# Moving the decode-state products of a hybrid decoder step to column groups and stacked high and low parts

### Which function is being tuned?

```python
def _hgrn2_chunked(q, k, v, logf, s0):
    '''S_t = diag(f_t) S_{t-1} + k_t outer v_t ; o_t = S_t^T q_t, in chunks.'''
    def step(S, blk):
        qb, kb, vb, gb = blk
        b = jnp.cumsum(gb, axis=2)
        ...
        o = (jnp.einsum('bhts,bhsv->bhtv', scores, vb)
             + jnp.einsum('bhtd,bhdv->bhtv', qb * jnp.exp(b), S))
        S = (jnp.exp(b_last[:, :, 0])[..., None] * S
             + jnp.einsum('bhsd,bhsv->bhdv', kb * jnp.exp(b_last - b), vb))
        return S, o
    S, o = lax.scan(step, s0, (qc, kc, vc, gc))

def _layer(x, s0, buf0, pos0, lb, norm_g, w_in, hgrn_norm_g, w_proj_a, w_pool, pool_scale, w_proj_b, w_out):
    h = _rmsnorm(x, norm_g)
    z = h @ w_in
    q, f, i, g_a, u, g_b, m_a, m_b = jnp.split(z, ...)
    ...
    o, s_new = _hgrn2_chunked(hd(qf), hd(kin), hd(i), hd(logf), s0)
    o = _rmsnorm(o, hgrn_norm_g) * jax.nn.silu(hd(g_a))
    y_a = o.reshape(B, T, W_A) @ w_proj_a
    ...
    out = x + (jax.nn.sigmoid(m_a) * y_a + jax.nn.sigmoid(m_b) * y_b) @ w_out
```

### What does the change do?

It acts on the last tile only, four times (once per head), and on the masks made at the start.

The old states' share of the output is taken in two steps. After the scores, the query columns (32 sample tokens) become the stationary operand, and the eight states are moved past them, 128 columns each, into four groups of 32 partitions of two regions of a PSUM bank; this gives every token against every state. ScalarE copies these 256 columns to SBUF, and two products with a constant 0/1 matrix (`sel`) pick and add, for each token, the row of its own state, at slot 4h+9.

The state update is one f32r product of 96 rows for each half, in place of an f32 product: the 96 rows are keys high, high, low against values high, low, high, stacked on partitions. VectorE makes both stacks, each by three instructions on 32 partitions, for each head. The masks for this are made by GpSimd behind a wait for the first tile's norm, and no longer ahead of tile 0.

```diff
@@ pe: small products @@
                         pe.matmul(B4[0:SAMPLE, PT:T], e2[:, PT:T], e1[:, PT:T], start=True,
                                   stop=True).then_inc(sc_done, 1)
+                        if last:
+                            sample_states(t, h)
                     if s == base + 8:
                         pe.wait_ge(ktm_made, nth(t, H, h))
                         pe.wait_ge(vtm_made, nth(t, H, h))
+                        if last:
+                            pe.wait_ge(so_made, h + 1)
...
             def sample_products(bank, v):
-                pe.matmul(bank[:], ktm[:, 3, :], v[:], start=True, stop=True).then_inc(p_done, 1)
+                pe.matmul(bank[:], ks[0:3 * SAMPLE], v[0:3 * SAMPLE], start=True, stop=True).then_inc(p_done, 1)
+
+            def sample_states(t, h):
+                pe.wait_ge(s0_landed[h % 2], 16 * (h // 2 + 1))
+                pe.wait_ge(vtm_made, nth(t, H, h))
+                for b in range(NB):
+                    r, j = divmod(b, 4)
+                    mm = pe.matmul(B6[j * CHUNK:(j + 1) * CHUNK, r * P:(r + 1) * P], q2[h % 2][:, PT:T],
+                                   s0[h % 2][:, b, :], start=True, stop=True)
+                mm.then_inc(so_done, 1)
@@ pe: outputs @@
                 if last:
-                    pe.wait_ge(s0_landed[h % 2], 16 * (h // 2 + 1))
-                    for b in range(NB):
-                        c = PT + b * NT
-                        mm = pe.matmul(B5[:, c:c + NT], s0[h % 2][:, b, :], q2[h % 2][:, c:c + NT],
-                                       start=False, stop=(b == NB - 1), skip_group_check=True)
+                    pe.wait_ge(smasks, SMASKS)
+                    for r in range(2):
+                        mm = pe.matmul(B5[:, PT:T], so[h // 2][:, r, :], sel[r][:].rearrange("p b n -> p (b n)"),
+                                       start=False, stop=(r == 1), skip_group_check=True)
@@ act: tile @@
+                        if s == 4 * h + 7 and last:
+                            act.wait_ge(so_done, h + 1)
+                            act.activation(so[h // 2][:], B6[:, 0:2 * P].rearrange("p (r v) -> p r v", v=P),
+                                           ACT.Copy).then_inc(so_made, 1)
@@ dve @@
+            def split_rows(out, src, made, value, places):
+                hi, lo = places
+                dve.tensor_copy(out[0:SAMPLE], src).then_inc(made, 1)
+                dve.tensor_copy(out[hi * SAMPLE:(hi + 1) * SAMPLE], src)
+                dve.wait_ge(made, value)
+                return dve.tensor_tensor(out[lo * SAMPLE:(lo + 1) * SAMPLE], src, out[0:SAMPLE].bitcast(F32),
+                                         ALU.subtract)
...
-                            dve.tensor_copy(ktm[0:SAMPLE, 3, :], B7[0:SAMPLE, 3 * P:4 * P]).then_inc(ktm_made, 1)
+                            rest = B7[0:SAMPLE, 3 * P:4 * P]
+                            if last:
+                                split_rows(ks, rest, split_k, h + 1, (1, 2)).then_inc(ktm_made, 1)
+                            else:
+                                dve.tensor_copy(ktm[0:SAMPLE, 3, :], rest).then_inc(ktm_made, 1)
                         if s == 4 * h + 6:
                             if last:
                                 dve.wait_ge(vtm_made, nth(t, H, h))
+                                v = vs[h // 2]
+                                split_rows(v, vtm[0:SAMPLE, 3, :], split_v, 2 * h + 1, (2, 1)).then_inc(split_v, 1)
+                                dve.wait_ge(split_v, 2 * h + 2)
+                                dve.wait_ge(smasks, SMASKS)
+                                n = 3 * SAMPLE
                                 for half in range(2):
                                     dve.tensor_tensor(
-                                        vms[half][0:SAMPLE], vtm[0:SAMPLE, 3:4, :].broadcast_to([SAMPLE, 4, P]),
-                                        bmask[0:SAMPLE, 4 * half:4 * half + 4].unsqueeze(2).broadcast_to([SAMPLE, 4, P]),
+                                        vms[half][0:n], v[0:n].bitcast(F32).unsqueeze(1).broadcast_to([n, 4, P]),
+                                        bmask[0:n, 4 * half:4 * half + 4].unsqueeze(2).broadcast_to([n, 4, P]),
                                         ALU.mult).then_inc(vms_made, 1)
@@ pool: masks @@
+            pool.wait_ge(xrs_made, 1)
+            for j in range(3):
+                m = bmask[j * SAMPLE:(j + 1) * SAMPLE]
+                sample_step(pool.affine_select(out=m, in_=m, ...))
+                sample_step(pool.affine_select(out=m, in_=m, ...))
+            for r in range(2):
+                sample_step(pool.memset(sel[r][:], 0.0))
+                sample_step(pool.affine_select(out=sel[r][:], in_=sel[r][:], ..., fill=1.0, ...))
```

More of the change, by code:

```diff
@@ L100 @@
                                 + [(s + 0.5, 4 + g) for s, g in MIX_SLOT.items()])]
-MASKS = 26
+MASKS = 24
+SMASKS = 10
 ZEROED = 9
@@ L209, in step_kernel @@
         snew = [put(f"snew{i}", [NB, P], F32, at) for i, at in enumerate((r3 + 4 * B, xr_at + 4 * NB * P))]
-        ktm = put("ktm", [4, P])
+        ktm_at = region(4 * 4 * P)
+        ktm = put("ktm", [4, P], F32, ktm_at)
+        ks = put("ks", [P], F32R, ktm_at + 3 * 4 * P)
+        so_at = [r3 + 7 * B, xr_at + 2 * 4 * NB * P]
+        so = [put(f"so{i}", [2, P], F32, at) for i, at in enumerate(so_at)]
+        vs = [put(f"vs{i}", [P], F32R, at + 2 * 4 * P) for i, at in enumerate(so_at)]
         vtm = put("vtm", [4, P])
         vms_at = region(2 * 4 * 4 * P)
-        vms = [put(f"vms{i}", [4, P], F32, vms_at + 4 * 4 * P * i) for i in range(2)]
+        vms = [put(f"vms{i}", [4, P], F32R, vms_at + 4 * 4 * P * i) for i in range(2)]
         xrs0 = put("xrs0", [T], F32, vms_at)
@@ L247, in step_kernel @@
         bmask = pad("bmask", [NB])
+        sel = [pad(f"sel{r}", [NB, NT]) for r in range(2)]
         ones = put("ones", [P], F32, sqh_at)
@@ L296, in step_kernel @@
         xacc_made, yacc_made, masks = sem("xacc_made"), sem("yacc_made"), sem("masks")
+        smasks, so_done, so_made, split_k, split_v = (sem("smasks"), sem("so_done"), sem("so_made"), sem("split_k"),
+                                                      sem("split_v"))
         y_made_pool = sem("y_made_pool")
@@ L1115, in tile @@
                         for v in vms:
-                            dve.memset(v[:], 0.0)
+                            dve.memset(v[:].bitcast(F32), 0.0)
                     if s == YNORM - 2 and not first(t):
@@ L1443, in _ @@
                                     pattern=[[-NT, NB], [0, NT]], channel_multiplier=1))
[L1445 to L1448, removed]
             step(pool.iota(rc[:], pattern=[[0, G], [1, BUF]], base=1, channel_multiplier=0,
@@ L1451, in _, with sample_step @@
             assert count[0] == MASKS
+            count[0] = 0
+            def sample_step(ins):
+                ins.then_inc(smasks, 1)
+                count[0] += 1
+                pool.wait_ge(smasks, count[0])
+            pool.wait_ge(xrs_made, 1)
+            for j in range(3):
+                m = bmask[j * SAMPLE:(j + 1) * SAMPLE]
+                sample_step(pool.affine_select(out=m, in_=m, compare_op=ALU.is_ge, fill=0.0, base=0,
+                                               pattern=[[-NT, NB]], channel_multiplier=1))
+                sample_step(pool.affine_select(out=m, in_=m, compare_op=ALU.is_ge, fill=0.0, base=NT - 1,
+                                               pattern=[[NT, NB]], channel_multiplier=-1))
+            for r in range(2):
+                sample_step(pool.memset(sel[r][:], 0.0))
+                sample_step(pool.affine_select(out=sel[r][:], in_=sel[r][:], compare_op=ALU.not_equal, fill=1.0,
+                                               base=r * P, pattern=[[-9 * NT, NB], [-1, NT]], channel_multiplier=1))
+            assert count[0] == SMASKS
             tile(0, False)
```

### Where does the old version spend its time?

One profiled execution on the slowest core, in us unless ns is written; L12 is line 12 of the kernel. 1 busy time (PEld: TensorE's weight loads), 2 busy tenths in 40 slices (PEclk: granted clock), 3 DMA queues, 4 the chain that ended last, 5 costly groups with the idle time before them and its releaser, 6 DMA issues.

```text
span 1409.2 us, 22473 instructions
## 1 busy us (share of the span) xinstructions
PE 1391.2 (99%) x8436; PEld 1369.5 (97%) x8436; DVE 920.1 (65%) x1517; ACT 691.2 (49%) x1045; POOL 248.0 (18%) x235
## 2 busy tenths in 40 slices
PE   9999999999999999999999999999999999999996
PEld 7999999999999999999999999999999999999996
DVE  7989655668874455788744558886445597674444
ACT  6565434355654343656633445665334465553332
POOL 2113021110121211011212020121220110130003
PEclk9999999999999999999999999999999999999998
DMA  6323533334236333333363334324433453434337
GB/s 204 106 77 105 204 119 119 105 121 153 90 91 216 120 119 108 121 126 105 108 212 116 98 118 153 106 93 152 167 120 105 131 165 121 130 110 168 117 103 84
DMA packets 53940, 179.18 MB, mean 127 GB/s; under 512 B 13888, under 2 KB 14144, under 8 KB 52160
## 3 DMA queue, kind: packets, MB, share of 16 engines
q1 hardware_dynamic: 53824, 177.64, 40.6%
HBM read 166.46 MB, written 11.16 MB: 126 GB/s over the span
## 4 chain that ended last, share of the span: by engine, by line
PE 88%; DVE 7%; ACT 2%; issue 2%; DMA 1%; DVEq 0%; SPq 0%; ACTq 0%
PE Z L451 27%; PE Z L453 26%; PE Z L452 26%; DVE wlo L925 1%; DVE xres L1245 1%; PE B L583 1%; PE B L506 1%; PE B L573 1%; DVE fac L978 1%; PE B L543 1%; ACT whi L712 1%; ACT L800 0%; DMA xin<-xT 0%; PE B L493 0%; PE B L548 0%
## 5 line engine op out<-in xcount | busy, mean ns | idle before, releaser
L925 DVE TENSOR_TENSOR wlo<-wraw,whi 128x1024 fp32r<-128x1024 f32 x280 | 367.2, 1312 | 340.1 <-ACT whi L712 340.1
L451 PE MATMUL Z<-hhi,whi 128*128 128x416 f32 x1576 | 559.6, 355 | 1.8 <-DVE wlo L925 1.2
L453 PE MATMUL Z<-hhi,wlo 128*128 128x416 f32 x1576 | 549.5, 349 | 0.0
L452 PE MATMUL Z<-hlo,whi 128*128 128x416 f32 x1576 | 549.4, 349 | 0.0
L712 ACT ACTIVATE whi<-wraw 128x1024 fp32r<-128x1024 f32 x280 | 295.4, 1056 | 438.5 <-PE Z L453 416.9
L451 PEld LDWEIGHTS Z<-hhi,whi 128*128 128x128 f32 x1576 | 296.0, 188 | 5.6 <-issue 4.1
L452 PEld LDWEIGHTS Z<-hlo,whi 128*128 128x128 f32 x1576 | 296.1, 188 | 2.0 <-issue 1.9
L453 PEld LDWEIGHTS Z<-hhi,wlo 128*128 128x128 f32 x1576 | 295.9, 188 | 0.3
L453 PE MATMUL Z<-mhi,wlo 128*128 128x416 f32 x320 | 112.3, 351 | 0.0
L452 PE MATMUL Z<-mlo,whi 128*128 128x416 f32 x320 | 111.9, 350 | 0.0
L451 PE MATMUL Z<-mhi,whi 128*128 128x416 f32 x320 | 111.5, 348 | 0.0
(11 more groups left out here) (231 smaller groups left out, 1715.3 us busy)
## 6 DMA issues: line engine op xcount, KB each, us to landing
wraw<-w_all SPq DMA_DIRECT2D x280, 512.0 KB, 3.5
xres<-xT SPq DMA_DIRECT2D x5, 1664.0 KB, 7.2
xin<-xT SPq DMA_DIRECT2D x4, 1664.0 KB, 7.5
yT<-xres SPq DMA_DIRECT2D x4, 1664.0 KB, 6.4
s<-s_in SPq DMA_DIRECT2D x4, 512.0 KB, 5.2
ss_out<-snew SPq DMA_DIRECT2D x4, 512.0 KB, 5.2
xin<-xT SPq DMA_DIRECT2D x4, 416.0 KB, 6.5
yT<-xres SPq DMA_DIRECT2D x3, 416.0 KB, 2.4
```

The lines of the kernel that those rows point to most:

```text
L451: pe.matmul(out, wh, xh, start=first, stop=False)
L452: pe.matmul(out, wh, xl, start=False, stop=False)
L453: return pe.matmul(out, wl, xh, start=False, stop=final)
L925: dve.tensor_tensor(wlo[n % RING][:], raw(t, n)[:], whi[n % RING][:].bitcast(F32), ALU.subtract).then_inc(wlo_made, 1)
```

### What were the times without the change?

| | |
|---|---|
| median of the runs | 1411.12 us |
| time of the profiled execution | 1410.88 us |
| its span | 1409.2 us |
| PE busy | 1391.2 us (99% of the span) |
| DVE busy | 920.1 us (65%) |
| ACT busy | 691.2 us (49%) |
| POOL busy | 248.0 us (18%) |
| chain that ended last | PE 88%, DVE 7%, ACT 2%, issue 2%, DMA 1% |
| last tile's slots 4 to 10 (1136 to 1152 us): DVE busy | 7.98 of 8.00 us, then 7.96 of 8.00 us |
| the same, PE busy | 8.00 of 8.00 us, then 6.82 of 8.00 us |

### What did the forecast say?

TensorE, busy 99% of the span, was taken as the bound: 8 us saved over four heads, 1.3 us given back, head 0's 0.55 us hidden in that wait, about -7 us, so 1404.3 us, 8 in 10 between 1401.5 and 1408.5.

### Faster or slower?

Run time went up by 0.74%.

The changed kernel takes 1421.16 us against 1411.05 us, a ratio of 1.0074 (95% interval 1.0063 to 1.0085): 10 us slower, where 7 us faster was forecast. The ratio is taken over the fast executions alone, which leaves out one of the five of the kernel before, at 2831.92 us. Each profiled execution's span is about 1.7 us shorter than its time (1419.5 us here, 1409.2 us before).

A forecast was written before the change was run, and what follows sets the result against it.

The forecast's parts named there:

- what would be given back: Last tile, head 0: five more VectorE instructions of 32 partitions, about 0.27 us each, start its state products about 1.3 us later.
- 8 us of saved work: TensorE, last tile: per head 1.71 + 1.26 - 0.55 - 0.43 = 2.0 us net, four heads 8 us.
- 1.3 us for the keys of the first head: Head 0, where VectorE is busy without a gap and TensorE already waited 1.18 us for keys: 1.3 us later.
- the added products, copies and splits: Per head: moved states 0.5 to 0.6 us, selecting products 0.43 us, one ScalarE copy, five VectorE instructions about 0.27 us each.
- the heads behind the first have room on VectorE: Last tile, heads after head 0: VectorE has room for the five added instructions, so only head 0 gives back 1.3 us.
- The four column groups overlap: Moved states on TensorE: products on separate groups of 32 columns overlap, so eight take 0.5 to 0.6 us per head.
- 1.7 us for them one after another: Moved states on TensorE: eight f32 products of 128 columns without overlap, 8 x 0.21 = 1.7 us, nothing gained.
- A one-pass update product: State update on TensorE: one f32r pass takes 0.23 us in place of 0.86 us; two save 1.26 us per head.
- The way to end slower that was named: Column groups don't overlap, ScalarE's new wait delays weight parts, splits hold up every head's keys: near 1414 us.
- ScalarE's wait: Part of the named way to end slower: ScalarE's new wait, for its one copy per head, delays the weight parts.

### Why was the prediction wrong?

**The step that failed is what would be given back.** Against 8 us of saved work the prediction set 1.3 us for the keys of the first head and put every wait on a transfer at nothing, without looking at one. Two kinds of transfer stayed where they were while the products around them moved or shrank: the load of a head's stored states and the store of its new ones. With both issued two slots earlier the changed kernel took 14 us (1.00%) less, of the 17 us between the forecast and the measured time. The load alone gave 6.8 us, the stores alone 3.7 us, and each alone left the kernel slower than the one before (1414.7 and 1417.3 us).

**The main cause: a load that was not moved with its use.** The change uses each head's stored states in slot 4h+7, two slots earlier than before, and leaves the load of the second head's (head 1's) states where it was, behind the weight load of slot 14, which itself waits for the low part of the weights. The chain of waits of the changed kernel shows it (start us, us, what):

```profile
1166.76 1.07 ACT whi L734
1167.85 1.24 DVE wlo L951
1169.47 4.36 DMA s<-s_in
1173.88 1.08 PE B L569 x16
```

The load was issued at 1169.47 us and took 4.36 us to land. TensorE stood 6.0 us, and 2.5 us more were lost at half clock behind it. Issuing the load two slots earlier took the ratio to the kernel before from 1.0074 to 1.0026, 6.8 us. The prediction listed the added products, copies and splits but never asked when the moved states would have landed.

**Time saved on TensorE is time only where TensorE is last.** The prediction said that the heads behind the first have room on VectorE. For the keys that held: TensorE waited for them only at head 0. For the new states it did not. The two slots of each head from the state products to the next head's transposes lost the old states' products and most of both updates, 2.4 us net of the selecting products (the 0.58 us of the moved states stand a slot earlier). In these same two slots VectorE must finish the new states of the head, behind the next head's decays and, in both kernels, behind the landing of the store that frees the buffer (6.9 us of waiting in three heads before, 7.0 us after). From the first product of slot 12 to the transposes of slot 14 the kernel before took 15.6 us (1173.60 to 1189.19) with 0.35 us of waiting at the end, the changed one 15.6 us (1181.35 to 1196.93) with 2.31 us, and 0.43 us more for the decayed state (`carry`) on the way:

```profile
1189.19 0.52 PE L543 MATMUL B<-ident,h_vt 128*128 128x128 f32 x3 [0.35 <-DVE snew L1052]
```

This is the line of the kernel before; that of the changed kernel has 2.31 us in its place. All that was saved there became waiting: 4.7 us over two heads, and 2.2 us for `wplo`, the low part of a weight of the pooling branch, at the end of the last head, with 1.7 us at half clock. Issuing the stores two slots earlier, besides the load, brought the time to 1407.6 us, below the kernel before; moving the last four state updates of a head up in VectorE's order brought 1405.6 us, near the 1404.3 us forecast. In the kernel before, the same two moves of load and stores were worth 1 us: its 0.3 us wait was the one sign that this path was nearly as long as TensorE's.

**The cost of a wait was taken as its length.** Nothing in the prediction spoke of TensorE's clock, which was 1.00 all through the last tile before, up to its end. Behind the waits of the changed kernel 4.2 us were lost at 0.50 of full speed, more than half of the 7.4 us saved. With only the stacked products changed (1412.1 us), the profiled execution lost 5.0 us this way. That is not all of it, though: two executions of that kernel whose mean granted clock was that of the kernel before took 1410.7 and 1410.8 us, no less than the kernel before, so waits alone would seem to have taken the gain there.

**What held.** The four column groups overlap: the eight moved states, sixteen records, take 0.58 us, forecast 0.5 to 0.6, where six records of the same 128 columns on the full width take 0.75 us (1154.96 to 1155.71 us in the kernel before), so sixteen would take 2.0 us, an estimate. (The prediction said 1.7 us for them one after another, at the price of the four-column products; its sum does not use it.) The Trainium skill says so too: its page TensorEngine Tiling (Array Packing), section Tiling Modes, states that different tiles can load weights and multiply in parallel. The trace agrees: 2.0 us by 0.58 us is 3.4 times. A one-pass update product was forecast at 0.23 us and took 0.31 us, which with the other terms makes the gain 7.4 us and not 8 us. The keys of head 0 were forecast 1.3 us late and are 1.28 us late (1148.04 to 1149.32).

**The way to end slower that was named was not the one.** The prediction put such a loss into column groups that don't overlap, ScalarE's wait and the splits. The groups overlap, and the splits cost 1.3 us at one head. ScalarE did stand 7.2 us for the moved states at head 1, and VectorE 11.6 us behind it, but both follow from the late load: with the load early the longest waits of this kind are 0.6 us on ScalarE and 3.3 us on VectorE.

### What carries over to other kernels?

When a change moves the use of a buffer earlier, look up in the timeline when its load is issued and when it lands, and move the load in the same edit; do the same for the store that frees a buffer which is now wanted sooner. Where an engine is busy 99% of the span, read the shortest wait of the stretch that is to shrink (here 0.3 us for the new states): it names the next path, and the time from the landing or product that starts this path to its end bounds what can be won. Count a wait on TensorE as longer than it is, since the products behind it may run at half clock: here each such fall cost 1.4 to 2.5 us.

### What did the runs show of the hardware?

The granted clock fell to 0.50 behind waits that were short beside the 6.0 us one. Behind the wait of 2.2 us for `wplo` it stayed there until about 1254 us, ten projection products. Behind the 2.2 us wait for the keys it fell in the profiled executions of three variants of the changed kernel (with the load moved, with the stores moved, and with the updates moved as well as both) and stayed at 1.00 in two (the changed kernel itself, and the one with load and stores moved), with the same work of TensorE in front. With only the stacked products changed it fell after a wait of just 0.43 us, next to 1.7 us of products with four moving columns, in which TensorE is shown as busy without a gap. In the kernel before, the same four-column products, with no wait in front and longer products behind, left the clock at 1.00.
